# A SwiGLU feed-forward on one core: the gated tiles of two chunks are transposed together, inside a pass, instead of chunk by chunk between two passes

**Profiler page.** How to read it: one execution, slowest core, us unless ns; L and a number is a source line. 1 busy time by engine, 2 the same in 40 slices (tenths; PEclk the granted TensorE clock), 3 DMA queues, 4 the chain that set the end, 5 groups by cost and what they waited for, 6 DMA issues and landing times.

```text
span 1248.8 us, 19448 instructions
## 1 busy us (share of the span) xinstructions
PE 1214.5 (97%) x6120; PEld 1017.2 (81%) x6120; DVE 801.1 (64%) x1214; ACT 670.1 (54%) x1117; POOL 153.7 (12%) x282
## 2 busy tenths in 40 slices
PE   7999999998999999999999999999899999999997
PEld 5888888777898888888888888877779988888886
DVE  6766546766756576665476665567667557767655
ACT  6655436644655466553466553456457546555444
POOL 1000003642210010000010000037322001000001
PEclk9999999989999999999999999998999999999999
DMA  8556564442563355565465565463345544555563
GB/s 332 199 172 217 182 212 164 135 135 106 183 201 129 123 191 194 176 211 192 157 204 194 174 211 191 158 214 103 102 169 163 168 159 135 203 175 195 180 213 130
DMA packets 32916, 220.06 MB, mean 176 GB/s; under 512 B 4272, under 2 KB 4528, under 8 KB 8768
## 3 DMA queue, kind: packets, MB, share of 16 engines
q1 hardware_dynamic: 32544, 218.98, 51.2%
q10 hardware_dynamic: 288, 0.02, 0.0%
HBM read 217.93 MB, written 1.05 MB: 175 GB/s over the span
## 4 chain that ended last, share of the span: by engine, by line
PE 89%; DVE 4%; issue 2%; POOL 2%; ACT 1%; DMA 1%; DVEq 0%; ACTq 0%; SPq 0%; POOLq 0%
PE acc L465 27%; PE acc L467 27%; PE acc L466 26%; PE tb L524 3%; DVE w_lo L1182 2%; PE mb L615 1%; PE acc L774 1%; PE mb L758 1%; DMA raw<-in_gu 1%; PE mb L711 1%; ACT w_hi L870 1%; DVE pg L1316 0%; POOL r_head L1679 0%; PE mb L713 0%; DVE xT_lo L1188 0%
## 5 line engine op out<-in xcount | busy, mean ns | idle before, releaser
L1182 DVE SCALAR_TENSOR_TENSOR w_lo<-raw,gains,w_hi 128x512 fp32r<-128x512 f32 x580 | 416.3, 779 | 46.5 <-ACT w_hi L870 45.4
L465 PE MATMUL acc<-w_hi,xT_hi 128*128 128x512 f32 x1024 | 411.3, 402 | 8.4 <-DVE w_lo L1563 4.0
L467 PE MATMUL acc<-w_hi,xT_lo 128*128 128x512 f32 x1024 | 402.7, 393 | 0.0
L466 PE MATMUL acc<-w_lo,xT_hi 128*128 128x512 f32 x1024 | 402.2, 393 | 0.0
L870 ACT ACTIVATE w_hi<-raw,gains 128x512 fp32r<-128x512 f32 x580 | 369.9, 714 | 40.4 <-PE acc L467 40.2
L465 PEld LDWEIGHTS acc<-w_hi,xT_hi 128*128 128x128 f32 x1024 | 194.4, 190 | 51.3 <-DVE xT_lo L1188 5.1
L467 PEld LDWEIGHTS acc<-w_hi,xT_lo 128*128 128x128 f32 x1024 | 194.1, 190 | 41.7
L466 PEld LDWEIGHTS acc<-w_lo,xT_hi 128*128 128x128 f32 x1024 | 194.6, 190 | 37.8
L1176 DVE TENSOR_TENSOR w_lo<-raw,w_hi 128x1024 fp32r<-128x1024 f32 x112 | 123.6, 1145 | 72.6 <-ACT w_hi L864 71.9
L935 ACT ACTIVATE th<-acc,r_half 128x256 f32<-128x256 f32 x88 | 41.7, 474 | 197.3 <-PE acc L467 196.9
L864 ACT ACTIVATE w_hi<-raw 128x1024 fp32r<-128x1024 f32 x112 | 105.4, 991 | 77.2 <-PE acc L467 77.2
(11 more groups left out here) (175 smaller groups left out, 1250.2 us busy)
## 6 DMA issues: line engine op xcount, KB each, us to landing
raw<-in_gu SPq DMA_DIRECT2D x92, 1024.0 KB, 5.2
raw<-in_down SPq DMA_DIRECT2D x32, 1024.0 KB, 5.0
raw<-in_in SPq DMA_DIRECT2D x24, 1024.0 KB, 5.1
raw<-in_kv SPq DMA_DIRECT2D x16, 1024.0 KB, 5.2
raw<-in_down SPq DMA_DIRECT2D x16, 768.0 KB, 4.1
raw<-in_out SPq DMA_DIRECT2D x8, 1024.0 KB, 5.1
raw<-in_q SPq DMA_DIRECT2D x8, 1024.0 KB, 5.2
raw<-in_o SPq DMA_DIRECT2D x8, 1024.0 KB, 5.1
```

The costliest lines, as they stand in the source:

```text
L465: pe.matmul(o, st_hi, mv_hi, start=first, stop=False)
L466: pe.matmul(o, st_hi, mv_lo, start=False, stop=False)
L467: return pe.matmul(o, st_lo, mv_hi, start=False, stop=last)
L1182: dve.scalar_tensor_tensor(w_lo[:, slot, k, :], raw[:, slot, k, :], gains[:, ds(g, 1)], w_hi[:, slot, k, :].bitcast(F32), ALU.mult, ALU.su ...
```

**Starting point.**

| | before |
|---|---|
| device time, median of 3 | 1249.93 us (1248.46 to 1251.76) |
| the profiled execution's own time | 1250.62 us |
| its span | 1248.8 us |
| mean granted TensorE clock | 0.989 of full speed |
| TensorE matmul busy | 1214.5 us (97%) |
| VectorE busy | 801.1 us (64%) |
| ScalarE busy | 670.1 us (54%) |
| TensorE's share of the chain that ended last | 89% |

**Computes.**

```python
def swiglu(h, w_gate, w_up, w_down):
    return (jax.nn.silu(h @ w_gate) * (h @ w_up)) @ w_down
...
    for l in range(DEPTH):
        x = x + 0.5 * rmsnorm(swiglu(rmsnorm(x, ffn1_pre_g[l]), ...), ffn1_post_g[l])
        ...
        x = x + 0.5 * rmsnorm(swiglu(rmsnorm(x, ffn2_pre_g[l]), ...), ffn2_post_g[l])
```

**Modification.** On TensorE the four transposes of a chunk no longer follow the first pass of the next chunk. Instead, at the even chunks 2, 4, 6, 8 and 10, between the two halves of the first pass (12 matmuls before, 12 behind), the transposes of the two chunks before it are made one after the other: eight matmuls. The call behind the first pair is gone. Chunk 10 is transposed as before, inside the down projection. ScalarE and VectorE make their copies for two chunks in one place, ahead of the tanh and the gating of the even chunk's first token tile. The number of transposes and copies stays the same.

```diff
                 def up(j, i=0):
+                    def two_before():
+                        h_transposes(l, f, j - 2, i)
+                        h_transposes(l, f, j - 1, i)
                     for t in range(TT):
-                        chunk_pass(l, c0 + j, q0 + j, t, xT_hi, xT_lo, x_ci=i * 4, x_q=i)
-                        if t == 0:
-                            h_transposes(l, f, j - 1, i)
+                        chunk_pass(l, c0 + j, q0 + j, t, xT_hi, xT_lo, x_ci=i * 4, x_q=i,
+                                   mid=two_before if t == 0 and j % 2 == 0 else None)
                 pair(l, c0, (q0, q0 + 1), (xT_hi, xT_lo), wait_tile=lambda t: wait_x(l, phase, t),
                      mids={1: lambda: x_transposes(l, phase, 1)})
-                h_transposes(l, f, 0)
...
                 def up(j, i=None):
+                    if j % 2 == 0:
+                        h_hi(j - 2, i)
+                        h_hi(j - 1, i)
                     tanh(j, 0, i)
-                    h_hi(j - 1, i)
                     split_hi(l, c0 + j + 1, 1, i)
                     tanh(j, 1, i)
                     split_hi(l, c0 + j + 2, 0, i)
...
                 tanh(1, 1, None)
-                h_hi(0, None)
                 split_hi(l, c0 + 3, 0)
...
                 def up(j, i=None):
+                    if j % 2 == 0:
+                        h_lo(j - 2, i)
+                        h_lo(j - 1, i)
                     gated(j, 0, i)
-                    h_lo(j - 1, i)
                     split_lo(l, c0 + j + 1, 1, i)
                     gated(j, 1, i)
                     split_lo(l, c0 + j + 2, 0, i)
...
                 gated(1, 1, None)
-                h_lo(0, None)
                 split_lo(l, c0 + 3, 0)
```

**Estimate beforehand.** The prediction took TensorE, which never stops in the feed-forward, to bound the kernel. Joining was to save 0.2 to 1.2 us, with 0.6 us taken, and the copies to cost nothing: 1249.3 us, range 1246.5 to 1252.0.

**After the run.** Run time stayed within half a per cent, down by 0.23%.

| | before | after |
|---|---|---|
| device time, median of 14 runs each | 1249.1 us (1247.88 to 1251.88) | 1246.22 us (1244.96 to 1249.71) |
| ratio after to before | | 0.9977, interval 0.9968 to 0.9986 |
| the profiled execution's own time | 1250.62 us | 1245.88 us |
| its span | 1248.8 us | 1243.8 us |
| its mean granted TensorE clock | 0.989 | 0.993 |

The kernel became 2.9 us (0.23%) faster. The interval of the ratio, taken of 1249.1 us, puts the gain between 1.7 us (0.9986) and 4.0 us (0.9968).

A forecast was written before the change was run, and what follows sets the result against it.

The forecast's parts named there:

- the term for joining: Feed-forward transposes: joining groups of four saves 0.2 to 1.2 us in all, of which 0.6 us was taken.
- TensorE bounds the feed-forward and never stops: Up half of a feed-forward, 34 to 140 us: TensorE busy for all 106.00 us, at the full granted clock.
- the copies moved on ScalarE and VectorE cost nothing: Feed-forward: the copies move into idle time of ScalarE and VectorE, ahead of the tanh, and should cost nothing.
- a wait in mid-pass: Mid-pass, 0.96 us slack: if lost, 0.5 us at 20 places, 10 us, 1260 us; slower by over 0.3%, chance 0.05.
- only TensorE's own time in the feed-forward can move the end: Feed-forward: TensorE never stops, so only what changes its own time can move the kernel's end; no separate size given.

**Why the prediction was right and wrong.**

The prediction was 1249.3 us with a range down to 1246.5 us, no measurable change; the measured 1246.22 us, 2.9 us less than the 1249.1 us of before, lies just under the range, and the move is real (ratio 0.9977, interval 0.9968 to 0.9986). Of the 3.1 us between forecast and measurement, 0.8 us is the starting point (1249.93 us of three runs, 1249.1 us of 14), 0.8 us the term for joining (0.6 us in place of 1.4 us), and 1.5 us a part of the gain that the prediction had put at nothing.

The main cause, as far as it is shown: half of the gain, about 1.4 us, is TensorE time in the feed-forwards, saved because 20 separate groups of four transposes fewer stand between the matmuls. Each feed-forward takes 145.08 us in place of 145.43 us. With the groups joined but left where they were it took 145.1 us and the kernel 1246.17 us; with the groups moved to mid-pass and not joined it took 145.43 us and the kernel 1248.73 us. The other half, about 1.5 us of the 2.9, is put down to the granted clock in the mixer, which the change doesn't touch. With TensorE kept at work in the mixer's waits, so that the clock stayed at 0.998 to 0.999, the change was worth 1.46 us by the means of five runs each, 1.85 us by their medians, and not 2.9; those runs spread over 2.0 us without the joining and 0.5 us with it, so the figure is a rough one.

Point by point:

- That TensorE bounds the feed-forward and never stops was right: it stayed busy for 106.00 of 106.00 us between 34 and 140 us, and the copies moved on ScalarE and VectorE cost nothing there (over at 65.25 us, before the next tanh at 66.28 us).
- That a wait in mid-pass was to be feared, but had 0.96 us of slack, was right: the last gated tile was done at 61.40 us and the transposes began at 62.37 us, 0.97 us later, with no wait; at all 20 places it was 0.96 to 1.00 us.
- That joining two groups saves a little of what surrounds a group, 0.2 to 1.2 us in all with 0.6 us taken, had the direction right and the term mis-sized: it measured 0.35 us in a feed-forward, 0.07 us for each of the 20 joins, 1.4 us in all, over the top of its own bounds. The prediction read 0.05 us around a group from one pair of passes, and took half of what that allowed. The matmuls show where the saving lies: several of the first ten behind a group end 0.230 to 0.237 us apart in place of 0.227 us. From the end of the matmul ahead of a group to the end of the twelfth behind it, less 0.109 us for a transpose and 0.2267 us for a matmul, mostly 0.028 or 0.053 us was left over before and 0.032 us behind a group of eight; 1.90 us over the 44 groups of before and 0.79 us over the 24 of after. That is 1.1 of the 1.3 us. What is left over isn't the same for every group: with each group of four cut into two groups of two, 36 groups more in the kernel, a group of two left 0.031 or 0.042 us over, and a feed-forward took 0.29 us more, 0.03 us for each group. What makes these matmuls slower wasn't tried.
- That only TensorE's own time in the feed-forward can move the end, so that the feed-forward's sum is the kernel's, was the step that failed: it held every other stage for constant, without a row for it, and the mixer isn't. TensorE waits in it, up to 1.98 us at a time, and behind such a wait the granted clock can fall to half: with the same wait of 1.98 and 1.97 us it was 0.50 for the next 6.8 us in the execution profiled before and 1.00 in the one after. The two mixers took 230.47 us before and 225.68 us after, 4.8 of the 5.0 us between the two profiled spans. Over the seven kernels profiled with the mixer's waits as they are, the mixers of the two layers, always the same 596 matmuls each, took 225.7 us with 13.7 us of them at half clock (two kernels), 227.4 us with 17.1, 228.9 us with 20.5, and 230.2 to 230.9 us with 23.9 (three kernels).

That the half clock belongs to these waits is shown: with 30 matmuls put into each mixer's waits, work that nothing uses, the kernel before took 1241.77 us in place of 1248.09 us beside it, and its two mixers 110.61 and 110.34 us. That the shorter time of the feed-forwards, and not the joined groups by themselves, brings the better clock is shown by the best one among these kernels, 0.993: it stood in 14 of 32 runs of the kernels with shorter feed-forwards (five of 14 with the change, four of seven with the groups joined between the passes, five of 11 with three transposes of each feed-forward left out and nothing joined), and in none of 83 runs of the others in which the mixer's waits weren't filled (52 of the kernel before, ten with the groups in mid-pass, ten with groups of two, 11 with the groups joined and the time given back by three transposes made twice). The joined kernel with the time given back took 1249.29 us, ratio 1.0004. That the shorter feed-forwards do it by moving the mixer's waits against the clock's own course is the likely way, and isn't shown.

What stays open is how much of the 1.5 us from the clock would come again. The mean clock was 0.9914 over the 14 runs with the change, and 0.9904, 0.9912 and 0.9909 in three sets of runs of the kernel before; over those, 0.001 of mean clock goes with about 1 us of span (1249.1 to 1249.6 us at 0.989, 1245.6 to 1246.5 us at 0.992, in one set). With three transposes of each feed-forward left out the best clock was frequent, but the worst was there too, the mean was that of before (0.9912), and the kernel's mean time fell by 1.95 us where the feed-forwards account for 1.7 us. So the shorter kernels reach a clock that the kernel before didn't reach in 52 runs; a lasting gain on average beyond the 1.4 us is not shown, and part of the 1.5 us may be luck of these 14 runs.

The Trainium skill, on the page "TensorE: Matmul & The Clock Gate" in Part 1, says that TensorE's clock is gated to 1.2 GHz when it idles and 2.4 GHz when it is busy. The trace agrees: 0.50 and 1.00 are the two levels granted, and in the mixers the 0.50 stands behind their waits. The Trainium skill says in the same part that the window over which the gate's monitor looks runs freely and isn't reset when a kernel starts. No run here shows the monitor; that the same wait was followed by half clock in one execution and not in another would fit.

**What to carry to other kernels.**

When TensorE never stops, its small groups of transposes between matmuls cost a little more than their own time: count the groups, read the surplus over several of them, and join what may be joined; here it was 0.07 us a join and it didn't matter where in the pass the group stood. Before a small gain is forecast in one stage, look whether a stage behind it has waits at which the granted clock falls: its time can then move by more than the gain itself, and two single profiles, which here differed by 4.8 us in a stage that nobody touched, don't tell what the change is worth. To see the bare size of a small change, keep TensorE at work in those waits in both kernels and compare the two.

**What was not expected of the hardware.**

Filling waits with useless matmuls made the kernel faster: 30 matmuls more in each mixer, and 1241.77 us in place of 1248.09 us beside it (ratio 0.9943, interval 0.9929 to 0.9956); in the profiled executions the two mixers lost their 23.9 us at half clock and took 9.5 us less (230.47 us against 220.95 us). A wait of TensorE costs more than its own length when the clock falls behind it: sixteen small matmuls behind a wait of 1.98 us took 1.77 us, and 1.11 us where the clock stayed full.
